# Modulation rows on four column tiles of the array, bias added by VectorE

## The chip, the core and the metric

The kernel runs on one core of one Trainium2 chip. The metric is the device time of one execution in microseconds (us). TensorE (PE) multiplies; its weight loads are listed apart as PEld. VectorE is DVE, ScalarE is ACT, GpSimd is POOL, and SyncE (SP) issues most DMAs. An engine works through its instructions in the order in which they were written and waits on semaphores; so does the DMA queue that an engine feeds.

## The reference

Two transformer blocks run one after the other over 256 tokens of width 1024, in float32; the first one has two layers with a latent stream x and a context stream ctx. What the change touches is the modulation of the first block:

```python
silu_c, silu_cc = jax.nn.silu(c), jax.nn.silu(c_ctx)
for i in range(DEPTH):                       # 2 layers
    mod_x = silu_c @ ada_w[i] + ada_b[i]     # 1024 x 6144 weights
    mod_c = silu_cc @ ada_w[i] + ada_b[i]
    sh1, sc1, g1, sh2, sc2, g2 = jnp.split(mod_x, 6, axis=-1)
    ...
    xn = _modulate(_rmsnorm(x, norm1_g[i]), sh1, sc1)
    ...                                      # mixer (layer 0: chunk mixer, layer 1: state-space scan)
    x = x + g1 * y_x
    x = x + g2 * _peer(_modulate(_rmsnorm(x, norm2_g[i]), sh2, sc2), ...)
```

So each layer needs six rows of 1024 for x and six for ctx: a product of two vectors with a matrix of 1024 x 6144, and a bias. In layer 1 the last four rows are needed for x alone.

## The kernel before, in words

**The modulation rows.** The 6144 columns of a layer come as 24 blocks of 256 columns, 1 MB each; eight blocks are a group (two of the six rows). Class `Rows` (L431 to L479) makes four groups: the three of layer 0 at the start (`ada0`) and the first of layer 1 (`ada1`), which runs as filling work in the expert stage of layer 0. A block lies in one of two slots of W; SP loads a slot when `w_used` says that PE is through with it. PE takes the two vectors as weights (128 rows by 2 columns) and streams 256 columns of the block, eight times (k = 0 to 7) into two partitions of a PSUM bank (L462), then adds the bias with a matmul of one row (L467). A float32 matmul is two MATMUL instructions in the trace, so a block is 16 and the bias 2. ACT copies each pair of blocks out of PSUM (L476) and stores a finished group to DRAM with one DMA (L479); POOL or SP load it back, spread over 128 partitions.

**The late rows.** The other two groups of layer 1 (16 blocks, x alone) are class `LateRows` (L1591 to L1639). They go in eight pairs of blocks through four buffers `ROW_IN`. DVE multiplies and adds 128 x 256 tiles over k (L1613, L1617), and PE only sums the 128 partitions and adds the bias (L1628, L1629): 8 MATMUL instructions a pair. ACT stores each pair.

**What surrounds the rows.** `first_sync`, `first_pe`, `first_act`, `first_dve` and `first_pool` write out the order on each engine by hand. At the start PE does groups 0 and 1, then the norm and the mixer of the context (L551, L593) with the matrices of the state-space scan in between (class `Matrices`: DVE L865 to L981, PE L850 and L856), group 2, the rest of the mixer (L629, L643 ...), and then the expert stage. The matrix work on DVE is a generator: `some(n)` does its next n operations; one chunk is 14 of them, seven that end with its input matrix (L865 to L962) and seven for its output matrix (L968 to L981).

In layer 1 the late rows lie among the steps of the state-space mixer. PE projects two token blocks (L1674), with late pair 0 after the first and pairs 1 and 2 after the second. Then comes a loop over eight chunks c: PE turns chunk c + 1 (L1407), computes the states of chunk c (L1419), and does late pair c + 3 while there is one. The turn needs the chunk cut by ACT (L1447) out of a buffer that SP has loaded (`load_chunk`, L1666). On SP the loads of late pairs (L1600) stand between these chunk loads, in one queue:

```python
for c in range(2, 4):
    statex.load_chunk(c)
    statex.load_matrices(c)
    late.load(c + 4)
```

After the loop a scan on DVE (`dve_scan`) needs the states of all chunks.

Of the kernel before, what the change touches and what calls it, by code (L numbers as in the profile page):

```python
# [15 lines left out]
ALU = mybir.AluOpType  # L16
# [88 lines left out]
def program(nc, t):  # L105
    with ExitStack() as ctx:
# [320 lines left out]
        ada_sums, ada_saved = Signal(sem("ada_sums")), Signal(sem("ada_saved"), 2)  # L427
# [4 lines left out]
        ONES = CON[0:1, C_TRI:C_TRI + 2]  # L432

        class Rows:


            def __init__(self, layer, grp, slots, banks, bias, stage, saved, before=None):
                self.layer, self.grp, self.slots, self.banks = layer, grp, slots, banks
                self.bias, self.stage, self.saved, self.before = bias, stage, saved, before
                self.n = [use(slots[j % 2]) for j in range(8)]  # L440
                self.sums, self.kept = ada_sums.plan(4), saved.plan(4)
                self.bias_at, self.stored = bias_in.plan(16), mod_stored.plan(16)
# [4 lines left out]
            def load_bias(self, eng):  # L447
                if self.sums:
                    eng.wait_ge(ada_sums.sem, self.sums)
                eng.dma_start(self.bias, t["ada_b"][self.layer:self.layer + 1, self.grp * 2 * D:(self.grp + 1) * 2 * D]  # L450
                              .rearrange("a (k c) -> a k c", k=8)).then_inc(bias_in.sem, 16)

            def pe(self, blocks, row0=0, per=1):
                for j in blocks:
                    s = self.slots[j % 2]
                    if j % 2 == 0:
                        pe.wait_ge(bias_in.sem, self.bias_at + 16)
                        pe.wait_ge(self.saved.sem, self.kept + j // 2 + 1 - len(self.banks))
                    pe.wait_ge(w_full[s], (self.n[j] + 1) * 16)
                    out = PS[0:2, self.banks[j // 2 % len(self.banks)], (j % 2) * COLS:(j % 2 + 1) * COLS]  # L460
                    for k in range(KT):
                        mm = pe.matmul(out, CS[:, k, :], W[:, s, k * COLS:(k + 1) * COLS], start=(k == 0), stop=False)  # L462
                        if k == KT - 1:
                            mm.then_inc(w_used[s], 1)
                        else:
                            yield from until("pe", row0 + (j * KT + k + 1) / per)
                    mm = pe.matmul(out, ONES, self.bias[:, j, :], start=False, stop=True)  # L467
                    if j % 2:
                        mm.then_inc(ada_sums.sem, 1)
                    yield from until("pe", row0 + (j + 1) * KT / per)  # L470

            def act(self, p):
                if p == 0 and self.stored:
                    a.wait_ge(mod_stored.sem, self.stored)
                a.wait_ge(ada_sums.sem, self.sums + p + 1)
                a.copy(self.stage[:, p * 512:(p + 1) * 512], PS[0:2, self.banks[p % len(self.banks)], :]).then_inc(self.saved.sem, 1)  # L476
                if p == 3:
                    a.wait_ge(self.saved.sem, self.kept + 4)
                    a.dma_start(mod_scr[self.layer, :, self.grp * 2 * D:(self.grp + 1) * 2 * D], self.stage).then_inc(mod_stored.sem, 16)  # L479
# [1097 lines left out]
        STAGE2 = [AR[0:1, at:at + 512] for at in (23680, 24192)]  # L1577
# [4 lines left out]
        ACC = HT[:, :, SEQ:SEQ + COLS]  # L1582
        ROW_IN = [XA[:, 2:4, :].rearrange("p t d -> p (t d)"), H[:, 2:4, :].rearrange("p t d -> p (t d)"), view(14464, BLK), view(16512, BLK)]
        BIAS2 = [AR[0:1, at:at + BLK].rearrange("p (k c) -> p k c", k=8) for at in (18560, 20608)]


        row_in, acc_ready, acc_steps, acc_taken = [sem(f"ada2_in{u}") for u in range(2)], sem("ada2_acc"), sem("ada2_steps"), sem("ada2_taken")
        row_saved, row_out, bias2_in = sem("ada2_saved"), [sem(f"ada2_out{u}") for u in range(2)], sem("ada2_bias_in")

        class LateRows:  # L1590
# [3 lines left out]
            ONE = CON[:, C_TRI + P - 1:C_TRI + P]  # L1594

            def load(self, p):
                for j in (2 * p, 2 * p + 1):
                    if j >= 4:
                        sp.wait_ge(acc_ready, p - 1)
                    sp.dma_start(ROW_IN[j % 4], t["ada_w"][32 + j]).then_inc(row_in[p % 2], 16)  # L1600

            def load_bias(self):
                for grp in range(2):
                    sp.dma_start(BIAS2[grp], t["ada_b"][1:2, (grp + 1) * 2 * D:(grp + 2) * 2 * D].rearrange("a (k c) -> a k c", k=8)
                                 ).then_inc(bias2_in, 16)

            def dve(self, p):
                if p >= 4:
                    v.wait_ge(acc_taken, p - 3)
                both = [(ROW_IN[j % 4], ACC[:, j % 8, :]) for j in (2 * p, 2 * p + 1)]  # L1610
                v.wait_ge(row_in[p % 2], (p // 2 + 1) * 32)
                for w, acc in both:
                    v.tensor_scalar(acc, w[:, 0:COLS], CS[:, 0, 0:1], None, ALU.mult).then_inc(acc_steps, 1)  # L1613
                for k in range(1, KT):
                    for i, (w, acc) in enumerate(both):
                        v.wait_ge(acc_steps, (p * (KT - 1) + k - 1) * 2 + i + 1 + p)
                        one = v.scalar_tensor_tensor(acc, w[:, k * COLS:(k + 1) * COLS], CS[:, k, 0:1], acc, ALU.mult, ALU.add)  # L1617
                        one.then_inc(acc_ready if k == KT - 1 and i else acc_steps, 1)

            def pe(self, p):  # L1620
                pe.wait_ge(acc_ready, p + 1)
                pe.wait_ge(bias2_in, 32)
                if p >= 2:
                    pe.wait_ge(row_saved, p - 1)
                for i in range(2):
                    j = 2 * p + i
                    out = PS[0:1, self.BANK + p % 2, i * COLS:(i + 1) * COLS]
                    pe.matmul(out, self.ONE, ACC[:, j % 8, :], start=True, stop=False)  # L1628
                    mm = pe.matmul(out, ONES[:, 0:1], BIAS2[j // 8][:, j % 8, :], start=False, stop=True)  # L1629
                mm.then_inc(acc_taken, 1)  # L1630

            def act(self, p):
                a.wait_ge(acc_taken, p + 1)
                if p >= 2:
                    a.wait_ge(row_out[p % 2], 16 * (p // 2))
                a.copy(STAGE2[p % 2], PS[0:1, self.BANK + p % 2, :]).then_inc(row_saved, 1)
                a.wait_ge(row_saved, p + 1)
                at = 2 * D + p * 512
                a.dma_start(mod_scr[1, 0:1, at:at + 512], STAGE2[p % 2]).then_inc(row_out[p % 2], 16)  # L1639

# [49 lines left out]
        class Outputs:  # L1690
# [177 lines left out]
        bias1, stage1 = AR[0:1, FILL:FILL + 2 * D].rearrange("p (k c) -> p k c", k=8), AR[0:2, FILL + 2 * D:FILL + 4 * D]  # L1868
        ada1 = Rows(1, 0, (2, 3), (3,), bias1, stage1, sums_taken)
# [22 lines left out]
        def fill_sync():  # L1892
            sp.wait_ge(mod_stored.sem, 48)
# [29 lines left out]
            sp.wait_ge(mod_stored.sem, 64)  # L1923
# [7 lines left out]
        def fill_pe():  # L1931
# [10 lines left out]
            yield from ada1.pe(range(8), ADA1_ROW, ADA1_RATE)  # L1942
# [3 lines left out]
        def fill_act():  # L1946
# [21 lines left out]
            for p in range(4):  # L1968
                yield from until("act", ADA1_ROW + 2 * KT * (p + 1) / ADA1_RATE + 1)
                ada1.act(p)  # L1970
# [5 lines left out]
        def fill_dve():  # L1976
# [18 lines left out]
            yield from norm2x.apply()  # L1995
            yield from normc.variances()
# [5 lines left out]
        def first_sync():  # L2002
            for one, n in [(one, 1) for one in w_used] + primed_sems:
                sp.sem_inc(one, n)
            for signal in (sums_taken, v_used, y_taken, q_saved, ada_saved):
# [4 lines left out]
            ada0[0].load_bias(sp)  # L2010
# [7 lines left out]
            ada0[1].load(0)  # L2018
            ada0[1].load_bias(sp)
            for j in range(1, 8):  # L2020
                ada0[1].load(j)
            ada0[2].load_bias(sp)
# [35 lines left out]
            for c in range(4, NCH):  # L2058
                statex.load_chunk(c)
                statex.load_matrices(c)  # L2060
                if c >= 5:
                    sp.wait_ge(acc_taken, 8)
# [17 lines left out]
        def first_pe():  # L2080
            pe.wait_ge(cond_done, 1)
            pe.wait_ge(con_in, 16)
            for i in range(2):
                drain(ada0[i].pe(range(8)))
# [5 lines left out]
            drain(ada0[2].pe(range(8)))  # L2090
# [10 lines left out]
            pe.wait_ge(ada_saved.sem, ada0[2].kept + 4)  # L2101
# [32 lines left out]
        def first_act():  # L2134
# [5 lines left out]
            for i in range(2):  # L2140
                for p in range(4):
                    ada0[i].act(p)
            drain(norm1c.turned())

# [1030 lines left out]
```

## Time and profile before

| | |
|---|---|
| median of 3 runs | 3890.2 us (3877.54 to 3904.52) |
| the profiled execution | 3923.6 us, its span 3921.4 us |
| granted TensorE clock, mean | 0.922 |
| busy in the span | PE 3423.6 us (87%), DVE 2295.7 (59%), ACT 1433.3 (37%), POOL 954.4 (24%) |
| modulation matmuls on PE (L462) | 512 MATMUL instructions, 129.7 us busy |
| DMA | 1151.21 MB, mean 294 GB/s |

The profiled execution is 0.9% longer than the median, so differences are taken within it and then set on the median. An engine's busy time says little about the end: the program goes through stages with different limits, and each is read by itself, from the table of stages (PEclk is the granted clock of TensorE, 1.00 for 2.4 GHz and 0.50 for 1.2; DMA share is how busy the 16 DMA engines were) and from the timeline, where the bracket behind a row names how long the engine had been idle and what ended that.

### The profile page before, as it was taken

Reading aid. Unit: us, or ns where it says so; the run is one execution under the profiler, and the core shown is the slowest. Engines: PE = TensorE matmul, PEld = TensorE weight load, DVE = VectorE, ACT = ScalarE, POOL = GpSimd, SP = SyncE. Lnnn points to the kernel's source line nnn. Section 1 sums busy time; section 2 is a strip of 40 time slices with the busy share of each in tenths; the row PEclk is TensorE's granted clock in tenths of the full one; section 3 lists DMA queues with packets and bytes.
Section 4 is the critical chain, followed back from the end, with each engine's and each line's share of the span. In section 5 each row is a group of like instructions: output and inputs, shape, how many; then the busy total and the mean of one; then the engine's idle time right before and its main releaser. Section 6 shows DMA issues by size and latency. Waiting matters only on the chain. (4 is left out here: it accounts for less than half of the span.)

```text
span 3921.4 us, 42239 instructions
## 1 busy us (share of the span) xinstructions
PE 3423.6 (87%) x13616; PEld 2216.1 (57%) x13616; DVE 2295.7 (59%) x5166; ACT 1433.3 (37%) x3556; POOL 954.4 (24%) x780
## 2 busy tenths in 40 slices
PE   7987799999998998987779888888769989799897
PEld 2756466554444654532458644444237779677797
DVE  5535666767667666677543466667641179312297
ACT  1212344434334344443222244444431156322265
POOL 0000334434333344444000154444530000000000
PEclk9877899999999999999859899999988889888999
DMA  7453999999999999999754499999972145222353
GB/s 263 174 191 143 411 417 417 420 420 406 420 404 414 409 408 415 414 406 366 316 210 148 182 421 421 421 421 418 410 287 81 59 163 185 83 104 78 114 183 122
DMA packets 175626, 1151.21 MB, mean 294 GB/s; under 512 B 21403, under 2 KB 28851, under 8 KB 41803
## 3 DMA queue, kind: packets, MB, share of 16 engines
q0 software_dynamic: 111632, 810.60, 50.4%
q1 hardware_dynamic: 57254, 320.52, 22.0%
q10 hardware_dynamic: 6560, 17.91, 1.2%
q8 instruction: 85, 1.39, 0.1%
q14 instruction: 95, 0.78, 0.0%
HBM read 1127.71 MB, written 21.25 MB: 293 GB/s over the span
## 5 line engine op out<-in xcount | busy, mean ns | idle before, releaser
L1128 PE MATMUL PS<-AR 128*128 128x512 f32 x3072 | 1506.6, 617 | 236.3 <-ACT AR L1186 229.5
L1313 POOL DMA_INDIRECT AR<-in_peer_uv,AR x768 | 949.8, 1237 | 1682.4 <-PE PS L1128 1110.1
L1289 DVE CUSTOM_DVE_ANT_0 AR<-AR,H 128x1024 f32<-128x1024 f32 x768 | 940.7, 1225 | 651.9 <-DMA AR<-in_peer_uv,AR 645.6
L1128 PEld LDWEIGHTS PS<-AR 128*128 128x128 f32 x3072 | 559.7, 193 | 851.7 <-issue 429.8
L1181 ACT ACTIVATE SM<-SM 128x1 f32<-128x1 f32 x768 | 155.3, 202 | 1117.9 <-DVE SM L1289 1116.6
L1089 PEld LDWEIGHTS PS<-HT,W 128*128 128x128 f32 x1536 | 299.7, 195 | 271.6 <-issue 255.2
L1089 PE MATMUL PS<-HT,W 128*128 128x256 f32 x1536 | 427.8, 387 | 2.0 <-issue 1.3
L1186 ACT ACTIVATE AR<-CON,SM 128x128 f32<-128x128 f32 x768 | 308.4, 402 | 49.1 <-PE PS L1128 24.7
L2548 PE MATMUL PS<-XP,WP 128*128 128x256 f32 x2112 | 264.5, 288 | 22.5 <-DVE WP L2705 15.5
L2548 PEld LDWEIGHTS PS<-XP,WP 128*128 128x128 f32 x2112 | 262.6, 197 | 26.1 <-issue 25.0
L1183 ACT ACTIVATE SM<-SM 128x1 f32<-128x1 f32 x768 | 226.3, 295 | 24.9
L593 PE MATMUL PS<-W,HT 128*128 128x256 f32 x768 | 194.3, 394 | 6.0 <-ACT AR L690 3.0
L593 PEld LDWEIGHTS PS<-W,HT 128*128 128x128 f32 x768 | 151.5, 199 | 37.9 <-issue 16.5
L2705 DVE TENSOR_TENSOR WP<-W,AR 128x2048 fp32r<-128x2048 f32 x66 | 151.3, 2292 | 2.3
L462 PE MATMUL PS<-W,SM 128*2 128x256 f32 x512 | 129.7, 394 | 25.3 <-DMA CON<-in_consts 15.0
L2657 ACT CAST WP<-AR 128x2048 fp32r<-128x2048 f32 x66 | 127.0, 1924 | 59.5 <-DVE AR L2537 59.5
L2548 PE MATMUL PS<-WP,GVP 128*128 128x512 f32 x528 | 127.8, 399 | 11.8 <-DVE GVP L2543 11.8
L2548 PEld LDWEIGHTS PS<-WP,GVP 128*128 128x128 f32 x528 | 100.5, 193 | 33.0 <-issue 12.6
L1419 PE MATMUL PS<-AR 128*128 128x32 f32 x512 | 87.3, 333 | 14.0 <-issue 12.3
L462 PEld LDWEIGHTS PS<-W,SM 128*2 128x2 f32 x512 | 38.7, 87 | 107.6 <-issue 56.6
L1419 PEld LDWEIGHTS PS<-AR 128*128 128x128 f32 x512 | 88.8, 262 | 18.6 <-issue 17.2
L968 DVE TENSOR_TENSOR AR<-AR 128x1024 f32<-128x1024 f32 x8 | 9.8, 1225 | 142.2 <-DMA mout_scr<-AR 142.1
(370 smaller groups left out, 3762.8 us busy)
## 6 DMA issues: line engine op xcount, KB each, us to landing
W<-in_peer_w_q SPq DMA_DIRECT2D x48, 1024.0 KB, 9.5
W<-in_ada_w SPq DMA_DIRECT2D x32, 1024.0 KB, 5.3
W<-in_ffn_gate SPq DMA_DIRECT2D x22, 1024.0 KB, 4.9
W<-in_ffn_val SPq DMA_DIRECT2D x22, 1024.0 KB, 4.8
W<-in_ffn_out SPq DMA_DIRECT2D x22, 1024.0 KB, 4.8
W<-in_cm_w_in SPq DMA_DIRECT2D x16, 1024.0 KB, 7.3
AR<-min_scr SPq DMA_DIRECT2D x16, 1024.0 KB, 9.1
AR<-in_peer_uv,AR POOLq DMA_INDIRECT x768, 14.7
```

Source lines behind the costliest of these rows:

```text
L462: mm = pe.matmul(out, CS[:, k, :], W[:, s, k * COLS:(k + 1) * COLS], start=(k == 0), stop=False)
L593: mm = pe.matmul(self.bank(i)[:, j * COLS:(j + 1) * COLS], HT[:, k, tb * P:(tb + 1) * P], W[:, slot, k * COLS:(k + 1) * COLS], start=(k == ...
L1089: mm = pe.matmul(PS[:, j % 2, 0:2 * P], W[:, j // 2, k * COLS + (j % 2) * P:k * COLS + (j % 2 + 1) * P], HT[:, k, first:first + 2 * P], st ...
L1128: mm = pe.matmul(PS[:, 4 + (u % 2) * 2 + c, :], self.DIAG[:, r % 4, :], self.UV[:, r % RING, D + c * 512:D + (c + 1) * 512], start=(k == 0 ...
L1181: a.activation(self.GELU[:, u % 2, one], self.ACTV[:, u % 2, one], ACT.Gelu_apprx_tanh).then_inc(gelu_done.sem, 1)
L1183: a.mul(self.WGT[:, u % 2, one], self.GELU[:, u % 2, one], self.GATE[:, u % 2, one]).then_inc(w_ready.sem, 1)
L1186: a.mul(self.DIAG[:, r % 4, :], IDENT, self.WGT[:, u % 2, k:k + 1]).then_inc(diag_ready.sem, 1)
L1289: v.tensor_tensor_reduce(rows_, rows_, H[:, self.tb(u), :], 1.0, 0.0, ALU.mult, ALU.add, self.ACTV[:, u % 2, k:k + 1]).then_inc(u_used.sem, 1)
L1313: g.indirect_dma_start(out=self.UV[:, r % RING, :], out_offset=None, in_=t["peer_uv"], in_offset=bass.IndirectOffsetOnAxis(ap=self.IDS[:, ...
L1419: mm = pe.matmul(PS[:, self.state_banks[c % ns], (i * 2 + x) * XB:(i * 2 + x + 1) * XB], self.slm[c % n][:, i, x, :], self.ut(c)[:, i, :], ...
L2548: mm = pe.matmul(out, lhs[i], rhs[j], start=(start and n == 0), stop=(stop and n == 2))
L2705: v.tensor_tensor(WP[:, s, 1, :], W[:, s, :], WT, ALU.subtract).then_inc(split_done, 1)
```

## The change

The 256 columns of a block are cut into four quarters of 64. Quarter c goes to partitions 32c and 32c + 1 of a PSUM bank, that is to another 32 columns of the array (`ADA_PART` is 64), so that a k-step of a block is four matmuls of 64 columns, and a block 32 matmuls (64 MATMUL instructions). All eight blocks of a group share one bank. The bias arrives laid out the same way, and DVE adds it while it reads the bank, 98 partitions by 512; ACT then issues four DMAs per group. The wait for the constants moves from PE's first matmul to the first that uses them. All three biases of layer 0 are loaded at the start. The late rows lose their DVE part: PE does the same 64 matmuls per pair of blocks, and a buffer is free when PE has used it (`row_used`), no longer when DVE has.

```diff
-            def pe(self, blocks, row0=0, per=1):
-                for j in blocks:
+            def pe(self, row0=0, per=1):
+                for j in range(8):
                     s = self.slots[j % 2]
...
-                        mm = pe.matmul(out, CS[:, k, :], W[:, s, k * COLS:(k + 1) * COLS], start=(k == 0), stop=False)
+                        for c in range(4):
+                            at = k * COLS + c * ADA_PART
+                            mm = pe.matmul(PS[32 * c:32 * c + 2, self.bank, j * ADA_PART:(j + 1) * ADA_PART], CS[:, k, :],
+                                           W[:, s, at:at + ADA_PART], start=(k == 0), stop=(k == KT - 1))
...
-                    mm = pe.matmul(out, ONES, self.bias[:, j, :], start=False, stop=True)
...
+            def add_bias(self):
+                v.wait_ge(bias_in.sem, 64 if self.layer else 48)
+                v.wait_ge(w_used[self.slots[1]], self.n[7] + 2)
+                v.tensor_tensor(self.stage.rearrange("p (a e) -> p a e", a=2), PS[0:ADA_LANES, self.bank, :].rearrange("p (a e) -> p a e", a=2),
+                                self.bias, ALU.add).then_inc(self.saved.sem, 1)
...
             def load(self, p):
                 for j in (2 * p, 2 * p + 1):
                     if j >= 4:
-                        sp.wait_ge(acc_ready, p - 1)
+                        sp.wait_ge(row_used, p - 1)
                     sp.dma_start(ROW_IN[j % 4], t["ada_w"][32 + j]).then_inc(row_in[p % 2], 16)
...
             def pe(self, p):
...
+                pe.wait_ge(row_in[p % 2], (p // 2 + 1) * 32)
+                for j in (2 * p, 2 * p + 1):
+                    for k in range(KT):
+                        for c in range(4):
+                            at = k * COLS + c * ADA_PART
+                            mm = pe.matmul(PS[32 * c:32 * c + 2, self.BANK + j // 8, j % 8 * ADA_PART:(j % 8 + 1) * ADA_PART], CS[:, k, :],
+                                           ROW_IN[j % 4][:, at:at + ADA_PART], start=(k == 0), stop=(k == KT - 1))
+                mm.then_inc(row_used, 1)
...
-            ada0[0].load_bias(sp)
+            for one in ada0:
+                one.load_bias(sp)
...
             pe.wait_ge(cond_done, 1)
+            for i in range(2):
+                drain(ada0[i].pe())
             pe.wait_ge(con_in, 16)
-            for i in range(2):
-                drain(ada0[i].pe(range(8)))
...
-            some(34)
+            some(8)
+            ada0[2].add_bias()
+            some(26)
             drain(mixc.dve_mix())
```

**Where instructions move: SP, the loads for the chunk loop.** `in_ada_w` are late pairs, `u_scr` chunks, `min_scr` a chunk's matrix; the first row is pair 5. Before:

```order
L1600 DMA AR<-in_ada_w 128x2048 [waits ada2_acc] x2
L1666 DMA AR<-u_scr 32x8x128 [waits ssm_uc_cut]
L1659 DMA AR<-min_scr 128x2048 [waits ssm_v_sums]
L1600 DMA XA<-in_ada_w 128x2048 [waits ada2_acc]
L1600 DMA H<-in_ada_w 128x2048 [waits ada2_acc]
L1666 DMA AR<-u_scr 32x8x128 [waits ssm_uc_cut]
L1659 DMA AR<-min_scr 128x2048 [waits ssm_v_sums]
L1600 DMA AR<-in_ada_w 128x2048 [waits ada2_acc] x2
L1666 DMA AR<-u_scr 32x8x128 [waits ssm_uc_cut]
```

Now:

```order
L1597 DMA AR<-in_ada_w 128x2048 [waits ada2_used] x2
L1652 DMA AR<-u_scr 32x8x128 [waits ssm_uc_cut]
L1645 DMA AR<-min_scr 128x2048 [waits ssm_v_sums]
L1597 DMA XA<-in_ada_w 128x2048 [waits ada2_used]
L1597 DMA H<-in_ada_w 128x2048 [waits ada2_used]
L1652 DMA AR<-u_scr 32x8x128 [waits ssm_uc_cut]
L1645 DMA AR<-min_scr 128x2048 [waits ssm_v_sums]
L1597 DMA AR<-in_ada_w 128x2048 [waits ada2_used] x2
L1652 DMA AR<-u_scr 32x8x128 [waits ssm_uc_cut]
```

The order stays; the wait of each late pair changes from a count that DVE raises (`ada2_acc`) to one that PE raises (`ada2_used`).

**PE, the same loop from the states of chunk 0 on.** Before, with pairs 3 and 4 as L1628 and L1629:

```order
L1419 MATMUL PS<-AR 128x32 [waits ssm_ut_saved,ssm_slm_in0]
L1419 MATMUL PS<-AR 128x32 x15
L1628 MATMUL PS<-HT,CON 1x256 [waits ada2_saved,ada2_bias_in,ada2_acc]
L1629 MATMUL PS<-AR,CON 1x256
L1628 MATMUL PS<-HT,CON 1x256
L1629 MATMUL PS<-AR,CON 1x256
L1407 MATMUL PS<-CON,AR 128x32 [waits ssm_uc_cut,ssm_ut_saved]
L1407 MATMUL PS<-CON,AR 128x32 x7
L1419 MATMUL PS<-AR 128x32 [waits ssm_ut_saved,ssm_slm_in1]
L1419 MATMUL PS<-AR 128x32 x15
```

Now, with pair 3 and the start of pair 4 as L1611:

```order
L1418 MATMUL PS<-AR 128x32 [waits ssm_ut_saved,ssm_slm_in0]
L1418 MATMUL PS<-AR 128x32 x15
L1611 MATMUL PS<-AR,SM 2x64 [waits ada2_in1]
L1611 MATMUL PS<-AR,SM 2x64 x63
L1406 MATMUL PS<-CON,AR 128x32 [waits ssm_uc_cut,ssm_ut_saved]
L1406 MATMUL PS<-CON,AR 128x32 x7
L1418 MATMUL PS<-AR 128x32 [waits ssm_ut_saved,ssm_slm_in1]
L1418 MATMUL PS<-AR 128x32 x15
L1611 MATMUL PS<-XA,SM 2x64 [waits ada2_in0]
L1611 MATMUL PS<-XA,SM 2x64 x31
```

A pair grows from 4 matmuls to 64 and waits for its own load (`ada2_in`); it stands directly ahead of the turn of the next chunk.

**DVE, matrix work around the third group's bias.** Before, the end of chunk 3's input half and the start of its output half:

```order
L873 TENSOR_TENSOR AR<-AR 128x1024
L875 TENSOR_TENSOR AR<-AR 128x1024 [waits dve_chain]
L961 COPY AR<-AR 64x8x16 [waits dve_chain]
L962 TENSOR_SCALAR AR<-AR 64x8x16
L961 COPY AR<-AR 64x8x16
L962 TENSOR_SCALAR AR<-AR 64x8x16
L968 TENSOR_TENSOR AR<-AR 128x1024 [waits ssm_mout_out]
```

Now (line numbers are one lower):

```order
L872 TENSOR_TENSOR AR<-AR 128x1024
L874 TENSOR_TENSOR AR<-AR 128x1024 [waits dve_chain]
L469 TENSOR_TENSOR XA<-PS,HT 98x512 [waits w_used1,ada_bias_in,dve_chain]
L960 COPY AR<-AR 64x8x16
L961 TENSOR_SCALAR AR<-AR 64x8x16
L960 COPY AR<-AR 64x8x16
L961 TENSOR_SCALAR AR<-AR 64x8x16
L967 TENSOR_TENSOR AR<-AR 128x1024 [waits ssm_mout_out]
L969 TENSOR_TENSOR AR<-AR 128x1024
```

The bias add stands in front of the four copies that end chunk 3's input half, and waits for the group's last block.

## Rows read from the trace of the kernel before

**Rows 1.** Page, costliest groups: line, engine, operation xcount | busy us, mean ns.
```profile
L462 PEld LDWEIGHTS PS<-W,SM 128*2 128x2 f32 x512 | 38.7, 87 | 107.6 <-issue 56.6
```

**Rows 2.** Stages: length, busy us of five engines, PEclk, DMA share, GB/s.
```profile
26.52:96.61 70.09, 61.88 (x252) 20.02 (x252) 54.11 (x115) 5.04 (x10) 1.05 (x2) 0.93 0.68 247
...
189.16:222.93 33.77, 32.78 (x146) 10.94 (x145) 7.47 (x10) 2.32 (x4) 0.00 (x0) 1.00 0.64 233
...
222.93:250.78 27.85, 14.55 (x81) 13.83 (x80) 12.58 (x12) 5.21 (x8) 0.00 (x0) 0.65 0.21 81
...
391.99:1905.00 1513.01, 1363.62 (x4235) 728.39 (x4236) 1013.22 (x2424) 620.17 (x1842) 593.63 (x504) 0.97 1.00 409
...
1957.00:2016.90 59.90, 57.79 (x233) 39.86 (x232) 31.13 (x102) 12.09 (x20) 0.00 (x0) 0.50 0.44 167
```

**Rows 3.** Timeline of PE, modulation blocks: start us, us, engine, line, operation [idle before <-releaser].
```profile
96.61 1.10 PE L551 MATMUL PS<-CON,H 128*128 128x128 f32 x8
...
206.20 3.61 PE L462 MATMUL PS<-W,SM 128*2 128x256 f32 x16 [0.23 <-DMA W<-in_ada_w]
...
210.26 3.62 PE L462 MATMUL PS<-W,SM 128*2 128x256 f32 x16
...
214.80 3.61 PE L462 MATMUL PS<-W,SM 128*2 128x256 f32 x16 [0.41 <-DMA W<-in_ada_w]
```

**Rows 4.** Timeline of DVE, 68 to 251 us.
```profile
68.86 1.23 DVE L542 TENSOR_TENSOR H<-H,AR 128x1024 f32<-128x1024 f32 x1
...
180.71 1.23 DVE L968 TENSOR_TENSOR AR<-AR 128x1024 f32<-128x1024 f32 x1
...
188.75 1.22 DVE L865 TENSOR_TENSOR AR<-AR 128x1024 f32<-128x1024 f32 x1
...
237.95 1.22 DVE L968 TENSOR_TENSOR AR<-AR 128x1024 f32<-128x1024 f32 x1 [41.17 <-DMA mout_scr<-AR]
...
250.78 4.29 DVE L740 SCALAR_TENSOR_TENSOR AR<-AR,SM 128x128 f32<-128x128 f32 x16
```

**Rows 5.** Timeline of PE, late rows and chunk loop.
```profile
1929.90 0.59 PE L1628 MATMUL PS<-HT,CON 128*1 128x256 f32 x2
...
1931.98 1.10 PE L551 MATMUL PS<-CON,H 128*128 128x128 f32 x8
...
1947.82 0.59 PE L1628 MATMUL PS<-HT,CON 128*1 128x256 f32 x2
...
1955.10 1.98 PE L1407 MATMUL PS<-CON,AR 32*128 32x32 f32 x16 [3.05 <-ACT AR L1447]
...
1963.97 1.01 PE L1628 MATMUL PS<-HT,CON 128*1 128x256 f32 x2
...
1967.73 1.05 PE L1407 MATMUL PS<-CON,AR 32*128 32x32 f32 x8
...
2026.59 1.03 PE L1407 MATMUL PS<-CON,AR 32*128 32x32 f32 x8 [9.70 <-ACT AR L1447]
```

**Rows 6.** Timeline of SP, the DMA queue of the late rows.
```profile
1948.53 0.33 SPq L1651 DMA_DIRECT2D u_scr<-H  x1
...
1951.16 1.23 SPq L1666 DMA_DIRECT2D AR<-u_scr  x2
...
1952.43 1.07 SPq L1600 DMA_DIRECT2D AR<-in_ada_w  x2
...
1954.98 0.55 SPq L1666 DMA_DIRECT2D AR<-u_scr  x1
```

**Rows 7.** Timeline of ACT, two cuts of the chunk loop.
```profile
1953.91 1.99 ACT L1447 COPY AR<-AR 32x1024 f32<-32x1024 f32 x2 [1.25 <-DMA AR<-u_scr]
...
1962.72 1.04 ACT L1447 COPY AR<-AR 32x1024 f32<-32x1024 f32 x1 [6.19 <-DMA AR<-u_scr]
```

**Rows 8.** Timeline of PE, matmuls with 32 weight columns.
```profile
2102.18 0.38 PE L1762 MATMUL PS<-AR 128*32 128x128 f32 x2
...
2102.40 0.38 PE L1763 MATMUL PS<-AR 128*32 128x128 f32 x2
```

More of the change, by code:

```diff
@@ L447, in load_bias @@
             def load_bias(self, eng):
[L448 to L451, printed above, removed]
-            def pe(self, blocks, row0=0, per=1):
-                for j in blocks:
+                eng.dma_start(self.bias, t["ada_b"][self.layer * 3 + self.grp].rearrange("p (a e) -> p a e", a=2)).then_inc(bias_in.sem, 16)
@@ L464, in pe @@
                             mm.then_inc(w_used[s], 1)
-                        else:
-                            yield from until("pe", row0 + (j * KT + k + 1) / per)
-                    mm = pe.matmul(out, ONES, self.bias[:, j, :], start=False, stop=True)
[L468 to L473, printed above, removed]
-                    a.wait_ge(mod_stored.sem, self.stored)
[L475 to L479, printed above, removed]
+                        yield from until("pe", row0 + (j * KT + k + 1) / per)
@@ L1603, in load_bias @@
                 for grp in range(2):
[L1604 to L1618, printed above, removed]
@@ new lines, in add_bias, with store @@
+            def add_bias(self, grp):
+                v.wait_ge(bias2_in, 32)
+                v.wait_ge(row_used, 4 * grp + 4)
+                v.tensor_tensor(STAGE2[grp].rearrange("p (a e) -> p a e", a=2), PS[0:ADA_LANES, self.BANK + grp, :].rearrange("p (a e) -> p a e", a=2),
+                                BIAS2[grp], ALU.add).then_inc(row_added, 1)
+            def store(self, grp):
+                a.wait_ge(row_added, grp + 1)
+                to = mod_scr[1, 0:1, (grp + 1) * 2 * D:(grp + 2) * 2 * D].rearrange("w (j c e) -> w j c e", j=8, c=4)
+                for c in range(4):
+                    a.dma_start(to[:, :, c], STAGE2[grp][32 * c:32 * c + 1, :].rearrange("w (j e) -> w j e", j=8)).then_inc(row_out[grp], 16)
@@ L1941, in fill_pe @@
             yield from until("pe", ADA1_ROW)
-            yield from ada1.pe(range(8), ADA1_ROW, ADA1_RATE)
+            yield from ada1.pe(ADA1_ROW, ADA1_RATE)
             yield from normc.pe()
@@ L1967, in fill_act @@
             yield from norm2x.turned()
-            for p in range(4):
-                yield from until("act", ADA1_ROW + 2 * KT * (p + 1) / ADA1_RATE + 1)
-                ada1.act(p)
+            yield from until("act", ADA1_ROW + 8 * KT / ADA1_RATE + 3)
+            ada1.store()
             yield from normc.stats()
@@ L1995, in fill_dve @@
             yield from norm2x.apply()
+            yield from until("dve", ADA1_ROW + 8 * KT / ADA1_RATE + 1)
+            ada1.add_bias()
             yield from normc.variances()
@@ L2017, in first_sync @@
                     mixc.load_in(j // 2 - 2)
-            ada0[1].load(0)
-            ada0[1].load_bias(sp)
-            for j in range(1, 8):
+            for j in range(8):
                 ada0[1].load(j)
-            ada0[2].load_bias(sp)
             for j in range(2):
@@ L2139, in first_act @@
             drain(norm1c.roots())
-            for i in range(2):
-                for p in range(4):
-                    ada0[i].act(p)
+            ada0[0].store()
             drain(norm1c.turned())
+            ada0[1].store()
             def matrices(c):
@@ L2163, in first_act @@
                 drain(mixc.act_in(b))
-            for p in range(4):
-                ada0[2].act(p)
+            ada0[2].store()
             matrices(3)
@@ L2191, in first_act @@
             drain(normd.turned((1,)))
-            late.act(0)
             statex.act_in_of(1)
-            for p in range(1, 3):
-                late.act(p)
             for c in range(2):
@@ L2202, in first_act @@
                 statex.act_forward(c)
-                if c + 3 < late.PAIRS:
-                    late.act(c + 3)
+                if c == 2:
+                    late.store(0)
                 if c >= NCH // 2:
@@ L2207, in first_act @@
             outs.act_save(0)
+            late.store(1)
             for c in range(1, NCH):
@@ L2225, in first_dve @@
         def first_dve():
+            for bank in (6, 7):
+                v.memset(PS[:, bank, :], 0.0).then_inc(ada_saved.sem, 1)
             prep.dve_arguments()
@@ L2234, in some @@
                     next(matrices, None)
-            some(36)
+            some(8)
+            drain(norm1c.apply())
+            ada0[1].add_bias()
+            some(28)
             mixc.dve_means()
@@ L2261, in first_dve @@
             drain(normd.apply((1,)))
-            for p in range(late.PAIRS - 1):
-                late.dve(p)
-            statex.dve_backward(0)
-            late.dve(late.PAIRS - 1)
-            for c in range(1, NCH // 2):
+            for c in range(NCH // 2):
                 statex.dve_backward(c)
+                if c == 1:
+                    late.add_bias(0)
             def backward_of(j):
@@ L2273, in first_dve @@
             outs.dve_scan(0, backward_of)
+            late.add_bias(1)
             outs.dve_scan(1)
```

94 lines of the change are left out of this document (43 added, 51 removed).

## The prediction

> **What bounds the kernel now.** I read the table of stages first. Three stretches hold work that the change touches. At the start PE works through modulation blocks: 70.09 us for the last fourteen blocks of groups 0 and 1 and 33.77 for group 2, PE busy nearly throughout, the transfers at 0.68 and 0.64 [rows 2]. In the expert stage of layer 0, where `ada1` fills in, DMA stands at 1.00 and 409 GB/s over 1513 us: whatever PE saves or adds there is covered by the gathers. In the chunk loop PE is busy 57.79 of 59.90 us, at a granted clock of 0.50, that is 1.2 GHz [rows 2]. All else is untouched.
>
> Then the timeline of PE inside group 2: blocks start at 206.20, 210.26 and 214.80, two of them waiting for `in_ada_w` [rows 3]. A block takes 4.06 us (3.62 of it the 16 MATMULs, 226 ns each), and two take 8.60, so a slot's load is back 8.60 - 4.06 = 4.54 us after its block ends. With two slots the pace is (4.54 + x)/2 per block for a block of x us: PE and the loads take turns, and half of what a block gets shorter is kept.
>
> Then the timelines of PE, SP and ACT around the late rows [rows 5 to 7]: who gives whom a buffer, and when.
>
> **What a new block costs.** No row has matmuls on neighbouring column tiles, so x is bounded. Matmuls with 32 weight columns and 128 moving columns start 2 per 0.22 us [rows 8], 110 ns each, the same per column as 226 ns for 256: time goes by the columns streamed, and the weight load is hidden. One after the other, 64 instructions of 64 columns take 64 x 56.5 ns = 3.62 us; four at a time a quarter, 0.9. I take half, 1.81: both MATMULs of a float32 product use the same tile, so the second follows the first and only the next tile can join it. At 1.2 GHz everything streamed doubles, as the pair rows do (1.01 against 0.59 us [rows 5]).
>
> The Trainium skill, "TensorE: Matmul & The Clock Gate", Part 3, says that a weight load overlaps running matmuls only where its row group differs. By that rule none would be hidden here, since all four tiles use all rows. Rows 8 speak against it: they too use all 128 rows, and no time is left between them.
>
> **Groups 0 and 1.** Fourteen blocks x (4.54 + 1.81)/2 = 44.5 us. Two mixer weights and the norm's rows, 3.5 MB or 8.6 us at 409 GB/s [rows 2], share the queue; the pauses of the new pace take part of it, I charge 5 (bounds 0 and 8.6). So 49.5 against 70.09: **20.6 us gained**. The earlier first matmul brings nothing by itself, since the third block's load queues behind 1 MB of context and the scan's parameters as before. Cover on the other side: the norm's last DVE operation ends at 70.1 [rows 4], 1.5 later now behind 0.6 MB of biases; PE would arrive at 96.61 - 20.6 = 76.0 [rows 3], so it does not wait.
>
> **Group 2.** Two blocks are loaded beforehand: 3 x 4.54 + 5x = 22.7 us against 33.77 (at 4.06 the same sum gives 33.9), 11.1 gained. Against it, DVE now stands in `add_bias` until the last block, with 26 steps of matrix work behind it, ahead of `dve_mix` (L740), on which PE waits. These are: bias add and four copies, some 1.5 (an estimate from operations of the same size); the output half of a chunk, 8.04 (180.71 to 188.75); the input half of the next, 8.0 (the same rows' speed); and 12.83 (237.95 to 250.78) [rows 4]: 30.4 us where 222.93 to 250.78 was 27.85 [rows 2]. It costs 2.5. **8.6 us gained.** The four short stores per group in place of one lie on ACT's queue between other work: nothing, while the norm does not wait for them; 1 us otherwise.
>
> **Late rows, before the loop.** Pair 0 moves from 2.08 us (1929.90 to 1931.98) to 2x, then 15.84 as before, then pairs 1 and 2, 4x [rows 5]. PE ends them at 1929.90 + 15.84 + 6x = 1956.6. Behind PE stands SP: pair 4's load waits for pair 2 on PE, and the store of the projected inputs (1948.53 [rows 6]) is behind it in the queue. From there: two issues 1.07, 2.1 MB in front of the store 5.1 (bounds 0 and 7), store to first chunk load 2.63, its landing 2.75, cut and turn 1.19 [rows 6, 7]: turn 0 at 1969.3 instead of 1955.10 [rows 5]. **14.2 us lost.**
>
> **Late rows, in the loop.** The order of PE is states, pair, turn, and that of SP is pair load, chunk load. Before, DVE freed the buffers early and the pair load went out at 1952.43, long ahead of pair and turn. Now pair loads 5, 6 and 7 wait for pairs 3, 4 and 5 on PE, the chunk for the very next turn stands behind each, and PE idles for the round trip: two issues 1.07 and 7.74 to the chunk's landing (1954.98 to 1962.72, also behind 2 MB), cut 1.04, hops 0.3: 10.1 us, three times [rows 6, 7]. **30.4 us lost** (bounds 8 and 12 each). The fourth such wait (9.70 us at 2026.59 [rows 5]) was there before. A pair at 1.2 GHz is 4x = 7.24 us against 3.76 (1963.97 to 1967.73), five times: **17.4 us lost**. What DVE saves is worth nothing here, since PE was the bound; the scan starts from the last states, and is late by the same amount.
>
> **Sum.** Lost 62.0, gained 29.2: 33 us slower. On the profiled execution's 3923.6 that is 3956; on the median, which lies 33 lower, 3890.2 + 33 = **3923 us**. In general the difference is 38x - 36, so every tenth of a us in a block counts 4.
>
> **Rivals.**
> *Four tiles at once* (x = 0.9). For it: the tiles share no columns; against it: the pairs of MATMULs per product. Groups 0 and 1 then run into the norm (71.6): 25.0 gained, group 2 13.1; lost are 8.7 before the loop, 30.4 in trips, and nothing in pairs (3.6 against 3.76). That gives 3891, and with the loop at 2.4 GHz 3882: not slower. It decides from x = 0.95 down. The same page's Part 3 reports 2.38 times for three column tiles; by that x would be an estimated 1.14 and the time 3898. No run here shows it yet.
> *No overlap* (x = 3.62): gained 7.5, lost 109: 3992. For it: nothing in the trace shows two matmuls at once.
> *Weight loads not hidden*, the page's rule as a mechanism here: 64 x (56.5 + 87 ns [rows 1]) = 9.2 us a block, above 4200. Rows 8 leave it little.
> *The trips are hidden* (the change does not do what I say on SP): chunks land while PE still has work. 3893. Against it: pair, then turn, stand next to each other on PE.
>
> **Chances.** Half overlap 0.42 (own range 3903 to 3945), four at once 0.30, none 0.19, weight loads exposed 0.02, trips hidden 0.07. Runs before spread 27 us, so under 1% (39 us) counts as no change. Slower by over 1%: all of no overlap and exposed loads and a third of half overlap, 0.36. Faster by over 1% needs hidden trips and full overlap together, 0.05. The rest, 0.59, is within 1%. The range goes from 3880, below four at once, to 3990, through half of the no-overlap case.
>
> **What would show it.** In the new profile: 64 MATMULs per block and its length (1.8 us at 2.4 GHz); a block pace of 3.2 us in groups 0 to 2; the context mixer's first transposes near 76; DVE reaching L739 some 30 us after group 2; turn 0 some 14 us later against pe_in's end; three waits of PE at the turn, each with ACT's cut and a `u_scr` load behind `in_ada_w` as the cause; pairs of 7 us. I am wrong if PE has no waits there, or if a block is far from 1.8 us, or if the clock in either stretch changes level.

## The result and the profile after

The change takes **3925.6 us** (median of 5 runs, 3913.5 to 3933.8) against 3892.0 before: a ratio of **1.0081, with a 95% interval of 1.0046 to 1.0117**. A second comparison with more runs of the kernel before gave 3923.2 against 3900.0, **1.0064 (1.0044 to 1.0084)**. By these medians the change is some 23 to 34 us slower, within the 1% that counted as no change. The forecast was 3923.

The profiled execution took 3933.8 us, its span 3931.9, only 10.5 longer than that of before (3921.4). The profiled execution of before was a long one: its first expert gather starts at 379.67 us, while the two experiments that keep its start untouched have it at 370.66 and 361.77; from `dve_mix` to that gather it takes 128.9 us, in all other profiles 119.8 to 124.6; and its stages behind the change are among the longest (table below). So sums are read per stretch here, and whole times from medians.

The page of the changed kernel, the modulation matmuls ([rows 1] is the weight load before):

```profile
L460 PE MATMUL PS<-W,SM 128*2 128x64 f32 x2048 | 59.4, 278 | 70.1 <-DMA W<-in_ada_w 70.1
...
L460 PEld LDWEIGHTS PS<-W,SM 128*2 128x2 f32 x2048 | 43.1, 108 | 96.3 <-DMA W<-in_ada_w 64.5
```

Four times as many instructions (2048 for 512) are busy for less than half the time (59.4 for 129.7 us), and TensorE now idles 70.1 us in front of them, all of it for loads.

The table of stages, the columns as in [rows 2]; the first three rows answer to its first three:

```profile
29.48:84.86 55.38, 25.92 (x896) 22.08 (x896) 40.69 (x101) 2.18 (x5) 1.05 (x2) 0.57 0.85 313
171.61:199.28 27.67, 12.70 (x513) 10.87 (x512) 0.00 (x0) 0.60 (x1) 0.00 (x0) 0.66 0.78 286
199.28:232.05 32.77, 17.92 (x82) 16.98 (x80) 29.64 (x35) 4.64 (x7) 0.00 (x0) 0.55 0.18 70
365.12:1880.00 1514.88, 1342.84 (x4602) 725.43 (x4603) 1015.00 (x2425) 618.82 (x1838) 601.05 (x504) 0.97 1.00 409
```

The last fourteen blocks take 55.38 us for 70.09, group 2 27.67 for 33.77, the way from its end to `dve_mix` 32.77 for 27.85. PE is busy only half of the first two, and the granted clock fell from 0.93 and 1.00 to 0.57 and 0.66. The expert stage is as it was.

Between the first two stretches lies the mixer of the context with the matrix work, which the change leaves alone. Before, and now:

```profile
96.61:189.16 92.55, 85.83 (x418) 76.48 (x417) 46.67 (x57) 22.80 (x34) 0.53 (x1) 0.87 0.46 171
84.86:171.61 86.75, 80.65 (x421) 71.67 (x418) 52.91 (x62) 22.43 (x33) 0.53 (x1) 0.92 0.48 173
```

It took 5.8 us less, at a granted clock of 0.92 for 0.87.

The timeline of PE at the start (start us, us, engine, line, operation, [idle before <-releaser]):

```profile
29.48 1.89 PE L460 MATMUL PS<-W,SM 128*2 128x64 f32 x64 [14.42 <-DMA W<-in_ada_w]
31.93 1.80 PE L460 MATMUL PS<-W,SM 128*2 128x64 f32 x64 [0.56 <-DMA W<-in_ada_w]
36.51 1.55 PE L460 MATMUL PS<-W,SM 128*2 128x64 f32 x64 [2.77 <-DMA W<-in_ada_w]
42.45 1.89 PE L460 MATMUL PS<-W,SM 128*2 128x64 f32 x64 [4.39 <-DMA W<-in_ada_w]
...
84.86 3.61 PE L550 MATMUL PS<-CON,H 128*128 128x128 f32 x16
```

Blocks come mostly in pairs, and every block waits for its load. The transposes start at 84.86 ([rows 3]: 96.61).

The timeline of DVE at the norm of the context ([rows 4] has its last operation at 68.86) and around group 2's bias add:

```profile
74.34 1.22 DVE L533 SCALAR_TENSOR_TENSOR AR<-AR 128x1024 f32<-128x1024 f32 x1 [7.54 <-DMA AR<-in_norm_g]
...
79.77 1.22 DVE L541 TENSOR_TENSOR H<-H,AR 128x1024 f32<-128x1024 f32 x1
...
199.46 0.69 DVE L469 TENSOR_TENSOR XA<-PS,HT 98x512 f32<-98x512 f32 x1 [34.86 <-PE PS L460]
...
219.22 1.23 DVE L967 TENSOR_TENSOR AR<-AR 128x1024 f32<-128x1024 f32 x1 [2.33 <-DMA mout_scr<-AR]
...
232.05 4.29 DVE L739 SCALAR_TENSOR_TENSOR AR<-AR,SM 128x128 f32<-128x128 f32 x16
```

The norm's rows are there at 74.34 (before: 63.43), and its last operation ends at 80.99. Later DVE idles 34.86 us for the last block of group 2 and has both halves of matrix work still ahead of `dve_mix`.

The timeline of PE at the late rows, answering to [rows 5]:

```profile
1905.77 1.07 PE L1611 MATMUL PS<-XA,SM 128*2 128x64 f32 x64
1906.66 1.08 PE L1611 MATMUL PS<-H,SM 128*2 128x64 f32 x64
...
1944.27 1.98 PE L1406 MATMUL PS<-CON,AR 32*128 32x32 f32 x16 [17.01 <-ACT AR L1446]
1946.18 7.04 PE L1418 MATMUL PS<-AR 128*128 128x32 f32 x32
1953.14 3.59 PE L1611 MATMUL PS<-AR,SM 128*2 128x64 f32 x128
1966.69 1.03 PE L1406 MATMUL PS<-CON,AR 32*128 32x32 f32 x8 [9.95 <-ACT AR L1446]
...
1988.04 1.03 PE L1406 MATMUL PS<-CON,AR 32*128 32x32 f32 x8 [9.68 <-ACT AR L1446]
...
2009.70 1.03 PE L1406 MATMUL PS<-CON,AR 32*128 32x32 f32 x8 [10.04 <-ACT AR L1446]
...
2043.91 1.03 PE L1406 MATMUL PS<-CON,AR 32*128 32x32 f32 x8 [10.22 <-ACT AR L1446]
```

A block of 64 MATMULs starts 0.89 us after the one before it at 2.4 GHz, and a pair takes 3.59 in the loop at 1.2. Three new waits stand at the turns; the fourth was there before (9.70). From late pair 0 to turn 0 it is 38.50 us for 25.20.

The timeline of SP there, answering to [rows 6]:

```profile
1925.53 1.87 SPq L1597 DMA_DIRECT2D AR<-in_ada_w  x2
1927.44 0.43 SPq L1597 DMA_DIRECT2D XA<-in_ada_w  x1
1928.27 0.34 SPq L1597 DMA_DIRECT2D H<-in_ada_w  x1
1928.66 0.47 SPq L1637 DMA_DIRECT2D u_scr<-H  x1
1940.40 1.29 SPq L1652 DMA_DIRECT2D AR<-u_scr  x2
...
1956.80 0.81 SPq L1597 DMA_DIRECT2D AR<-in_ada_w  x2
1957.65 0.55 SPq L1652 DMA_DIRECT2D AR<-u_scr  x1
```

Pairs 3 and 4, 4 MB, went out right in front of the store at 1928.66, and the chunk load that waits for the store follows 11.74 us later. At 1956.80, when pair 3 has left PE, pair 5 goes out, and the next chunk 0.85 behind it.

### The profile page after: what moved, and what is told of

The parts are those of the page before. It is cut to its first block and busy times, and to the rows that moved or that the text cites. A ratio compares the mean times of both kernels' runs of the same rounds, so it can differ in the third digit from the quotient of the medians.

```text
span 3931.9 us, 46945 instructions
## 1 busy us (share of the span) xinstructions
PE 3323.7 (85%) x16048; PEld 2220.7 (56%) x16048; DVE 2253.9 (57%) x5046; ACT 1420.4 (36%) x3532; POOL 950.5 (24%) x780
## 5 line engine op out<-in xcount | busy, mean ns | idle before, releaser
L2535 PE MATMUL PS<-WP,GVP 128*128 128x512 f32 x528 | 127.9, 399 | 11.8 <-DVE GVP L2530 11.8
L460 PE MATMUL PS<-W,SM 128*2 128x64 f32 x2048 | 59.4, 278 | 70.1 <-DMA W<-in_ada_w 70.1
L1484 DVE COPY AR<-PS 64x256 f32<-64x256 f32 x16 | 8.3, 594 | 153.6 <-PE PS L1418 153.6
```

The source lines that it names most:

```text
L2535: mm = pe.matmul(out, lhs[i], rhs[j], start=(start and n == 0), stop=(stop and n == 2))
```

## The experiments

The first four ran together on one chip, the next four on another, the last two on a third. Times are medians, ratios against the kernel before on the same chip. "Late stretch" is from the first projection of layer 1 to the first output of the scan's mixer on PE; "behind" is from the last gather of layer 1 to the end, where all kernels execute the same instructions.

| kernel | first gather at | late stretch | behind | time | ratio, 95% interval |
|---|---|---|---|---|---|
| before | 379.67 | 152.77 | 1031.3 | 3892 to 3902 | |
| the change | 352.97 | 193.81 | 1028.1 | 3925.6 | 1.0081 (1.0046 to 1.0117) |
| 1 early alone | 359.83 | 154.29 | 1014.9 | 3886.2 | 0.9963 (0.9948 to 0.9978) |
| 2 late alone | 370.66 | 191.02 | 1018.6 | 3936.9 | 1.0086 (1.0063 to 1.0110) |
| 3 loop order | 355.53 | 144.15 | 1011.5 | 3870.3 | 0.9922 (0.9900 to 0.9945) |
| 4 both orders | 355.03 | 131.04 | 1028.3 | 3872.6 | 0.9924 (0.9902 to 0.9946) |
| 5 the change again | 357.04 | 191.87 | 1028.3 | 3923.2 | 1.0064 (1.0044 to 1.0084) |
| 6 one tile | 371.37 | 227.82 | 1031.4 | 3991.1 (1 run) | |
| 7 four slots | 357.18 | 192.93 | 1028.1 | 3933.7 | 1.0073 (1.0051 to 1.0095) |
| 8 all early | 330.93 | 131.75 | 1011.2 | 3836.5 | **0.9841 (0.9817 to 0.9864)** |
| 9 before, both orders | 361.77 | 173.03 | 1028.2 | 3911.1 | 1.0032 (1.0014 to 1.0050) |
| 10 store order | 355.74 | 181.21 | 1021.2 | 3908.3 | 1.0022 (1.0005 to 1.0039) |

**1 and 2. Each half alone.** Kernel 1 takes `Rows` from the change and `LateRows` from before, kernel 2 the reverse.

> The modulation rows of the start and of the expert stage on four column tiles, the late rows as before. Theory (the two halves pull against each other): in the profiles the context mixer's dve_mix comes at 232.05 us instead of 250.78, 18.7 earlier, and nothing behind it takes that back, so 3892 - 19 = 3873 (3865 to 3877). Rival (the gathers of the expert stage, whose DMA share is 1.00, absorb an earlier start): 3892, no change.

> The late rows on four column tiles, the rows of the start as before. Theory: the stretch from the first projection to the first output of the scan's mixer grows by 41.0 us (152.77 to 193.81 in the two profiles), all of it on the path: 3892 + 41 = 3933. Rival (the late loss is smaller, and the start brings nothing): 3892 + 34 = 3926, the whole of the change's difference.

The start gains 15.5 us (3886.2 against 3901.7), the late rows lose 35.2 (3936.9). Kernel 1 came within 4 us of the 19 of its theory, so the gathers don't absorb the start: from the first gather to the first projection of layer 1 it takes 1537.5 us there and 1534.8 before. Kernel 2's 35.2 lies nearer to the rival's 34 than to the theory's 41, but the other half of that rival, a start that brings nothing, is refuted by kernel 1. The two halves add up to 20.

A single pair of profiles would not show the start's gain. `dve_mix` comes at 250.78, 250.19 and 241.41 us in the three profiles with the start of before, and at 232.05 to 240.08 in the six with that of the change. The medians of these, 250.2 and 234.9, lie 15.3 apart, as the times do.

**5. The change again.**

> The change itself, unaltered, beside the other runs on one chip. Theory (the two halves add up, -15 for the start and +35 for the late rows): 20 us above the kernel before. Rival (the halves make each other worse, as the first comparison's +33.6 could say): 30 to 36 above it.

23 us above, close to the sum of the halves; but the interval goes from 17 to 33 us and does not rule out the rival's 30. The first comparison's 33.6 may lean on its five runs of before: their median is 3892, that of the three later comparisons 3900 to 3902.

**6. One tile for all.**

```diff
-    mm = pe.matmul(PS[32 * c:32 * c + 2, self.bank, j * ADA_PART:(j + 1) * ADA_PART], CS[:, k, :],
+    mm = pe.matmul(PS[0:2, self.bank, j * ADA_PART:(j + 1) * ADA_PART], CS[:, kk, :],
...
```

The loops of this kernel also go quarter by quarter and not k by k, in `Rows` and in `LateRows`.

> All matmuls of 64 columns go to one and the same column tile, so that nothing can overlap (the four quarters overwrite each other; the modulation is not computed). Theory (four tiles ran at once in the change): a block takes 3.62 us at 2.4 GHz where it took 0.89, and 7.2 at 1.2 GHz where it took 1.79; pairs in the chunk loop take 14.5 us instead of 3.6, which alone makes the loop 50 us longer. Rival (matmuls of 64 columns by 2 are that quick wherever they go): 0.9 to 1.8 us a block and no change of the loop.

PE's timeline of this kernel, late pair 0:

```profile
1922.97 3.73 PE L1612 MATMUL PS<-XA,SM 128*2 128x64 f32 x64
1926.54 3.74 PE L1612 MATMUL PS<-H,SM 128*2 128x64 f32 x64
```

From start to start 3.57 us, four times the 0.89 of the change: the tiles run fully side by side. The late stretch is 34 to 36 us longer than in the change's two profiles; 50 was too much, as the pairs in the loop took 8.5 to 9.1 and not 14.5, part of each at 2.4 GHz.

**3, 10 and 4. SP's order.** Kernel 3 loads each chunk one turn earlier, kernel 10 moves the store and two chunk loads ahead of pairs 3 and 4, kernel 4 does both. The edit of kernel 4:

```diff
-            late.load(3)
-            late.load(4)
             statex.store_inputs(1)
             for c in range(2):
                 statex.load_chunk(c)
-            late.load(5)
+            late.load(3)
+            late.load(4)
             for c in range(2, 4):
                 statex.load_chunk(c)
-                statex.load_matrices(c)
-                late.load(c + 4)
-            for c in range(4, NCH):
-                statex.load_chunk(c)
+            for c in range(2, NCH):
                 statex.load_matrices(c)
+                if c < 5:
+                    late.load(c + 3)
+                if c + 2 < NCH:
+                    statex.load_chunk(c + 2)
                 if c >= 5:
```

> The change, with one thing altered on SyncE: inside the chunk loop each chunk is loaded one turn earlier, ahead of the pair load that waits for TensorE. Theory (head-of-line wait in SP's queue): the three waits of TensorE of 9.95, 9.68 and 10.04 us at the turns go, and the fourth of 10.22, which the kernel before had too: 3926 - 30 to - 40 = 3886 to 3896. Rival (the DMAs themselves are the limit, 2 MB per turn; the wait only moves to the pairs or the matrices): 3920 to 3926.

> As the run before, and ahead of the loop the store of the second projected block and the first two chunk loads go before pair loads 3 and 4. Theory: the store to chunk load time falls from 11.7 us (1928.66 to 1940.40) to about 2.7, so another 9 less than with the loop's order alone: 3877 to 3887, below the kernel before. Rival (chunk 0 is then early but pair 3's buffers come late, so that TensorE waits at the pair instead): the same as with the loop's order alone.

> The change with only the order ahead of the chunk loop altered: the store of the second projected block and two chunk loads ahead of pair loads 3 and 4. Theory: the store no longer has 2 MB in front of it and turn 0 comes 13 us earlier, the three round trips in the loop stay: 10 to 14 us below the change. Rival (as the fourth run beside the third: 13 us less in the stretch, nothing in the whole, because the stages behind run at a lower granted clock): within 3 us of the change.

Kernel 3, PE from turn 0 on:

```profile
1945.90 1.98 PE L1406 MATMUL PS<-CON,AR 32*128 32x32 f32 x16 [18.98 <-ACT AR L1446]
1947.80 7.04 PE L1418 MATMUL PS<-AR 128*128 128x32 f32 x32
1954.77 3.41 PE L1611 MATMUL PS<-AR,SM 128*2 128x64 f32 x128
1958.11 0.68 PE L1406 MATMUL PS<-CON,AR 32*128 32x32 f32 x8
1958.72 4.74 PE L1418 MATMUL PS<-AR 128*128 128x32 f32 x32
```

All four waits at the turns are gone. The stretch fell by 49.7 us, more than the 39.9 of the waits, and the time ended below the expected range: with PE waiting less, every other state now runs partly at 2.4 GHz (4.74 us for 7.04). Its median is 53 us below the change's, and 0.8% below the kernel before.

In kernel 10 turn 0 comes early, and the round trips stay:

```profile
1933.33 0.66 PE L1406 MATMUL PS<-CON,AR 32*128 32x32 f32 x8 [4.06 <-ACT AR L1446]
...
1955.66 1.03 PE L1406 MATMUL PS<-CON,AR 32*128 32x32 f32 x8 [9.86 <-ACT AR L1446]
```

Its median is 15 us below the change's. In kernel 4 the stretch falls by another 13 us, yet its median is that of kernel 3. In the profiles the 13 us are given back behind, in work that is the same in both; the table of stages there, of kernel 3:

```profile
2854.94:3866.40 1011.46, 887.73 (x5056) 766.34 (x5054) 489.57 (x814) 386.46 (x639) 1.93 (x1) 0.90 0.34 122
```

and of kernel 4:

```profile
2842.63:3870.90 1028.27, 904.94 (x5056) 777.26 (x5055) 489.56 (x814) 386.68 (x639) 1.93 (x1) 0.88 0.33 120
```

The same 5056 matmuls are busy 17.2 us longer at a granted clock of 0.88 for 0.90, and that covers the whole difference of 16.8. All twelve profiles line up in this way: from 887.1 us of PE busy in 1011.2 (kernel 8) to 908.9 in 1031.4 (kernel 6), with DVE and ACT busy the same to within 0.5 us. What decides the length stays open. That the order of kernel 4 brings on the longer one is not shown: kernel 10, with the same move of the store, kept its gain.

**9. The kernel before with both orders.**

> The kernel before, late rows still multiplied on VectorE, with the two changes of SyncE's order from the fourth run. Theory (the order mattered to the kernel before only through its one wait of 9.70 us, and the late rows on TensorE are the better place once the order is right): the stretch from the first projection to the first output falls from 152.77 to about 143, the whole by 10 us. Rival (the order is all there is, and where the late rows are summed does not matter): the stretch falls to the 131 of the fourth run, the whole by 20.

Both were wrong: the stretch grew to 173.03, the whole by 11.5 us. DVE's timeline there, pair 3:

```profile
1951.28 0.62 DVE L1613 TENSOR_SCALAR HT<-AR,SM 128x256 f32<-128x256 f32 x2 [22.29 <-DMA AR<-in_ada_w]
```

and PE's:

```profile
1957.49 1.01 PE L1628 MATMUL PS<-HT,CON 128*1 128x256 f32 x2 [4.41 <-DVE HT L1617]
...
1987.53 7.01 PE L1419 MATMUL PS<-AR 128*128 128x32 f32 x32 [13.03 <-DVE AR L1485]
...
2012.27 7.01 PE L1419 MATMUL PS<-AR 128*128 128x32 f32 x32 [13.00 <-DVE AR L1485]
```

On DVE the late pairs stand ahead of the copies of the backward states (L1485). Pairs that are loaded later hold DVE up, and then the states wait 13 us for a copy, twice. The old order of SP fed DVE. With the new order the late rows on TensorE are worth 42 us of stretch (131.04 against 173.03), and 22 against before with its own order.

**7. Four slots.** The loads of groups 0 and 1 go through four slots of W.

```diff
-        ada0 = [Rows(0, i, (0, 1), 6 + i % 2, HT[0:ADA_LANES, 2 * i:2 * i + 2, 0:COLS],
+        ada0 = [Rows(0, i, (0, 1, 2, 3) if i < 2 else (0, 1), 6 + i % 2, HT[0:ADA_LANES, 2 * i:2 * i + 2, 0:COLS],
...
```

> The change, with groups 0 and 1 loaded through four slots of W instead of two (the first two mixer weights follow behind them). Theory (two loads in flight set the pace of 3.9 us a block, not TensorE): the twelve blocks after the wait for the third come at 2.6 us, the rate of 409 GB/s, and end near 61 instead of 84; TensorE then waits for the norm, whose rows come back after VectorE's bias add at 57, and the first transposes start at 72 to 76 instead of 84.86: 9 to 13 us below the change. Rival (1 MB in 3.9 us is what the memory gives at this time): no change.

PE's timeline of this kernel:

```profile
34.77 1.89 PE L460 MATMUL PS<-W,SM 128*2 128x64 f32 x64 [13.89 <-DMA W<-in_ada_w]
...
65.33 0.93 PE L460 MATMUL PS<-W,SM 128*2 128x64 f32 x34 [0.30 <-issue]
83.40 1.94 PE L550 MATMUL PS<-CON,H 128*128 128x128 f32 x8 [17.14 <-issue]
```

and DVE's, the norm's rows:

```profile
79.30 1.23 DVE L533 SCALAR_TENSOR_TENSOR AR<-AR 128x1024 f32<-128x1024 f32 x1 [7.24 <-DMA AR<-in_norm_g]
```

Half of the theory held: twelve blocks from 34.77 to 66.26 are 2.6 us each. But nothing was gained, since the norm came no earlier, and PE waited 17.14 us in front of the transposes. The two blocks more at the front delay the scan's parameters by 5.3 us (ACT's first use goes from 24.44 to 29.71), DVE's powers stand behind these, and group 0's bias add behind those (62.16 for 56.91). The norm's rows reach DVE at 79.30, in the change at 74.34.

**8. All early.** Kernel 4, and all 24 blocks of layer 0 through four slots ahead of the norm; group 2 is gone from the mixer.

```diff
-            for i in range(2):
-                drain(ada0[i].pe())
+            for one in ada0:
+                drain(one.pe())
...
-            drain(ada0[2].pe())
...
```

> Both orders of SyncE's late loads as in the fourth run, and in addition all 24 modulation blocks of layer 0 through four slots at the very start, ahead of the context's norm, so that group 2 no longer stands in the middle of the mixer. Theory: blocks end near 82, transposes start at 80 to 84, the 27.7 us of group 2 and VectorE's idle 34.9 us behind it leave the path: 30 to 55 us below the fourth run, 3818 to 3843. Rival (VectorE's matrix work sets the time of dve_mix anyway): within 10 us of the fourth run, 3863 to 3873.

36 us below kernel 4 and **63.5 below the kernel before: it beats both**. Its DVE timeline:

```profile
89.90 1.23 DVE L533 SCALAR_TENSOR_TENSOR AR<-AR 128x1024 f32<-128x1024 f32 x1 [17.63 <-DMA AR<-in_norm_g]
...
209.95 4.28 DVE L739 SCALAR_TENSOR_TENSOR AR<-AR,SM 128x128 f32<-128x128 f32 x16
```

The norm now waits 17.63 us for its rows, which are stored and loaded while 1 MB blocks still come in, so the transposes start at 94.00 and not at 84; `dve_mix` still comes 23 us earlier than in kernel 4 (232.99). Not all of the 36 us is shown to be the edit's: of the 39.5 between the two profiles, 24.1 lie in front of the first gather and 17.0 in the stages behind, which took 1011.2 us for 1028.2 over the same instructions; 1.6 go the other way.

## Why the prediction came out right

The time was right to 3 us, and so was the sign, and the loss sits where I put it, in the late rows and mostly in the waits of SP's queue. But gain and loss were both too large, by 10 to 14 and by 21 to 27 us, and that the two errors nearly cancelled is luck; by the halves alone the change costs 20 us, by the second comparison 23, where I had 33. By its steps:

| step | predicted | measured |
|---|---|---|
| block x at 2.4 GHz | 1.81 us | 0.89; 1.79 at 1.2 GHz |
| transposes after groups 0 and 1 | 76.0 | 84.86 |
| the norm's last operation ends | 71.6 | 80.99 |
| group 2 | 22.7 | 27.67 |
| its end to `dve_mix` | 30.4 | 32.77 |
| gained at the start | 29.2 | 18.7 in the profiles, 15.5 in medians (kernel 1) |
| late pair 0 to turn 0 | 14.2 more | 13.3 more |
| three round trips | 10.1 each | 9.95, 9.68, 10.04 |
| a pair in the loop | 7.24 | 3.59 |
| lost in the late rows | 62.0 | 41.0 in the stretch, 35.2 in medians (kernel 2) |

**What a block costs** failed: I took half an overlap, and kernel 6 shows a full one, 4.0 times. The rival *four tiles at once* had the block right and the total wrong (3891), because it let groups 0 and 1 end at 71.6, with the norm. The rival *weight loads not hidden* fell: 64 matmuls start within 0.89 us though all use 128 rows. The Trainium skill, "TensorE: Matmul & The Clock Gate", Part 3, says in its list of what overlaps that a weight load overlaps running matmuls only where the row group differs; the trace disagrees with that: every one of the 64 has its own weight load, and all use the same rows.

**Groups 0 and 1** were mis-sized for another reason. A block did take 1.8 us there, as assumed, but by the clock: PE busy 25.92 of 55.38 us was granted 0.57, the change of level that I had named as what would make me wrong. What failed is the load's way back of 4.54 us, taken from group 2, where one load at a time was under way. By the same formula 55.38 us for fourteen blocks make 3.96 each and a way back of 2 x 3.96 - 1.79 = 6.1; [rows 2] with blocks of 4.06 make 2 x 5.01 - 4.06 = 6.0. So the formula with the stretch's own value gives the saving: 14 x (4.06 - 1.79) / 2 = 15.9 against the 14.7 measured. Both values are means that hold the pauses for the mixer weights, which I had charged apart with 5 us. Another 3.0 us went at the front, which I had put at nothing: the third block starts at 29.48 and not at 26.52, and SP issued the load of the context in front of it at 11.80 and not at 8.79, behind two biases more.

The **norm as cover** failed too, and it would have held PE had the blocks come as forecast: it ends at 80.99 and not at 71.6, since its rows' load went out at 61.65 (before: 56.85) and took until 74.34 (63.43). Kernel 7 shows it bind.

**Group 2** missed in the same way: the blocks now come in pairs, and two loads share the queue. Behind it, the 2.33 us that DVE waits for `mout_scr` at 219.22 were not in the sum. So of the 18.7 us gained at the start in the profiles 11.8 lie in front of the transposes, where I had 20.6, and 1.2 in group 2 and behind it, where I had 8.6. The other 5.8 lie in the mixer between them, and that the change brought these is not shown: from the transposes to `dve_mix` it takes 149.4 to 154.3 us in the three profiles with the start of before and 147.2 to 154.0 in the six with the new one.

**Before the loop** two errors cancelled. Six blocks at 2.4 GHz cost 5.3 us where I charged 10.9, and the store had 4 MB in front of it where I counted 2.1: store to chunk load took 11.74 us for my 7.7, outside the bounds. Kernels 10 and 4 show what the order is worth here, 13 us of the stretch.

**In the loop** the trips were right in place, number and size, and kernel 3 shows the cause: with each chunk load ahead of the pair load that waits for TensorE they vanish. The **pairs** were mis-sized, 17.4 us charged and none lost (3.59 for 3.76).

Slower by over 1%, at 0.36 (its parts add up to 0.35), hung on the block: it took the third of the half-overlap case and all of no overlap.

## What to carry to other kernels

When work moves to an engine that others wait for, the loads that it frees move too: reread every queue that holds them, since here the order of SP turned a gain of 22 us in the stretch into a loss of 41. Take a load's return time from the stretch in which it will run, with as many loads under way. An order of transfers belongs to the engine that consumes them; it has to be written anew when the consumer changes (kernels 4 and 9).

## What the hardware showed

- Float32 matmuls of 64 columns on four column tiles, all with 128 rows, ran four at once: 0.89 us for 64 MATMULs against 3.57 on one tile, both at a granted clock of 1.00. Each MATMUL has its own weight load, and on one tile too they start 55.8 ns apart, the streaming time of before (226 ns for 256 columns).
- The faster blocks ran mostly at the lower clock: in group 2 the granted clock was 1.00 before, with PE busy 32.78 of 33.77 us, and is 0.66 now, with PE busy 12.70 of 27.67 and waiting for loads between the blocks. In the loop it rose again in parts when the waits were taken out (kernel 3).
- The stages behind the change took 1011 to 1031 us for the same 5056 matmuls in the twelve profiles. TensorE's busy time goes along (887 to 909 us), and the granted clock was 0.90 in the shortest and 0.88 in the longest. A difference of 20 us between two single profiles can come from there alone.
